# Down panels six pairs behind, up products around the turn of x2, merge sums ahead of low parts

**Profile.** One profiled execution on the slowest core, in us unless ns is written; L12 is line 12 of the kernel. 1 busy time (PEld: TensorE's weight loads), 2 busy tenths in 40 slices (PEclk: granted clock), 3 DMA queues, 4 the chain that ended last, 5 costly groups with the idle time before them and its releaser, 6 DMA issues.

```text
span 325.2 us, 5266 instructions; the slowest of 8 cores (317.5 to 325.2 us)
## 1 busy us (share of the span) xinstructions
PE 293.9 (90%) x1970; PEld 231.8 (71%) x1970; DVE 262.9 (81%) x475; ACT 193.0 (59%) x322; POOL 28.9 (9%) x38
## 2 busy tenths in 40 slices
PE   0459999899999989999999999889999999999944
PEld 0459995699848985355566755557999899999822
DVE  0555697986599999898987889994378999999984
ACT  0667896972385247476589687644255466667621
POOL 2001664060010110000000000000000000000001
PEclk9969999999999999999999999999699999999995
DMA  6999999880159923999598999999968999999401
GB/s 110 255 286 336 308 347 327 286 303 2 25 192 289 317 84 124 332 329 337 199 363 269 301 322 340 320 319 353 340 243 312 313 327 321 344 344 338 196 2 33
DMA packets 13273, 85.30 MB, mean 262 GB/s; under 512 B 1532, under 2 KB 1660, under 8 KB 3904
## 3 DMA queue, kind: packets, MB, share of 16 engines
q1 hardware_dynamic: 12760, 83.83, 78.0%
q0 software_dynamic: 272, 1.05, 1.0%
q10 hardware_dynamic: 216, 0.09, 0.2%
HBM read 84.70 MB, written 0.26 MB: 261 GB/s over the span
## 4 chain that ended last, share of the span: by engine, by line
PE 40%; DVE 38%; DMA 8%; issue 5%; ACT 4%; SPq 4%; ACTq 0%; DVEq 0%
DVE wlo L1040 20%; PE bank L1181 10%; PE bank L1183 9%; PE bank L1182 9%; DMA x<-x_rows 8%; DVE taps L1145 3%; DVE conv L1154 3%; PE bank L1415 2%; ACT whi L839 2%; PE bank L1221 2%; PE bank L1200 2%; DVE work L1082 2%; PE bank L1436 2%; DVE taps L1140 1%; PE bank L1228 1%
## 5 line engine op out<-in xcount | busy, mean ns | idle before, releaser
L1040 DVE TENSOR_TENSOR wlo<-raw,whi 128x1024 fp32r<-128x1024 f32 (+2 forms) x119 | 136.6, 1189 | 19.6 <-ACT whi L839 19.1
L839 ACT ACTIVATE whi<-raw 128x1024 fp32r<-128x1024 f32 (+2 forms) x120 | 116.4, 1022 | 8.6 <-DMA raw<-panel 5.0
L1228 PE MATMUL bank<-x_t,raw 128*128 128x66 f32 x352 | 55.2, 255 | 1.2 <-DVE x_t L967 0.6
L1228 PEld LDWEIGHTS bank<-x_t,raw 128*128 128x128 f32 x352 | 52.4, 194 | 1.7 <-issue 0.8
L1181 PE MATMUL bank<-whi,xn_hi 128*128 128x256 f32 x128 | 38.1, 297 | 16.0 <-DVE wlo L1031 12.4
L1181 PEld LDWEIGHTS bank<-whi,xn_hi 128*128 128x128 f32 x128 | 25.9, 202 | 16.5 <-issue 12.4
L1182 PE MATMUL bank<-whi,xn_lo 128*128 128x256 f32 x128 | 37.6, 293 | 0.0
L1183 PE MATMUL bank<-wlo,xn_hi 128*128 128x256 f32 x128 | 37.5, 293 | 0.0
L1181 PE MATMUL bank<-whi,xo_hi 128*68 128x512 f32 (+2 forms) x96 | 36.1, 380 | 0.0
L1182 PE MATMUL bank<-whi,xo_lo 128*68 128x512 f32 (+2 forms) x96 | 34.9, 367 | 0.0
L1183 PE MATMUL bank<-wlo,xo_hi 128*68 128x512 f32 (+2 forms) x96 | 34.9, 366 | 0.0
(11 more groups left out here) (210 smaller groups left out, 549.1 us busy)
## 6 DMA issues: line engine op xcount, KB each, us to landing
raw<-panel SPq DMA_DIRECT2D x71, 1024.0 KB, 9.9
raw<-panel SPq DMA_DIRECT2D x4, 512.0 KB, 13.0
x_tok<-x SPq DMA_DIRECT2D x4, 512.0 KB, 18.5
raw<-panel SPq DMA_DIRECT2D x2, 592.0 KB, 21.4
x_feat<-x_features SPq DMA_DIRECT2D x1, 1024.0 KB, 16.6
mem_feat<-mem_features SPq DMA_DIRECT2D x1, 1024.0 KB, 18.9
mem_tok<-mem POOLq DMA_DIRECT2D x1, 1024.0 KB, 11.1
x_feat<-x_features SPq DMA_DIRECT2D x2, 256.0 KB, 8.4
```

What stands on the lines that cost most here:

```text
L839: act.activation(whi[split_at[p] % N_SPLIT][:, sl], raw[place[p]][:, sl], ACT.Copy)\
L1040: dve.tensor_tensor(wlo[at][:, sl], raw[place[p]][:, sl], whi[at][:, sl], ALU.subtract)\
L1228: return pe.matmul(ps[:, c * UPR:(c + 1) * UPR], w[:, k, c * P:(c + 1) * P], x2_t[:, k, :], start=start, stop=stop)
```

**Timings so far.**

| What | us |
|---|---|
| median of 3 runs | 324.05 |
| lowest and highest | 323.15, 324.66 |
| profiled execution, span of the slowest core (core 7) | 325.2 |
| spans of the 8 cores in it | 317.5 to 325.2 |
| busy on that core: PE, DVE, ACT | 293.9, 262.9, 193.0 |
| low parts on DVE (L1040), 119 | 136.6 |
| high parts on ACT (L839), 120 | 116.4 |

**Reference program.**

```python
# D_MODEL = 1024, SEQ = 512, D_FF = 2816, one layer, float32
merged = gates[:, :, 0] * y_a + gates[:, :, 1] * y_b + gates[:, :, 2] * y_m
x = x + merged @ w_o                                  # "wo" panels; the result is x2
up = causal_dwconv(rmsnorm(x, g_ffn) @ w_up, conv_f_w)  # "up" panels, three taps
gate, val = jnp.split(up, 2, axis=-1)
return x + (jax.nn.silu(gate) * val) @ w_down         # "down" panels
```

**Change tried.** The lag of the down panels goes from 4 to 6 pairs. The first pair's product takes feature tiles 0 to 3 of both its panels before the turn of x2's second half and tiles 4 to 7 after it; four gate tiles of the second pair for each of its two column groups stand between. The turn moves behind the split and the first part of up 0. The low parts behind the last memory merge product and behind the wo products now follow those products' sums. The sum of squares and the row factors use the score banks with semaphores of their own, in place of turn banks, and come one step later.

```diff
@@ -58,7 +58,7 @@
 C_GATE = C_QM + 512
 QI_COLS = (IH * ID + ID + IH) // 2
 KI_AT = IH * ID - QI_COLS
-LAG = 4
+LAG = 6
 HL_A = 12
 DOWN = [(k, 2) for k in range(0, FT - 2, 2)] + [(FT - 2, 1), (FT - 1, 1)]
 N_COLUMNS = 3 * 2 * FT + 40
@@ -126,13 +126,17 @@
             continue
         if (kind, i) == ("wo", 3):
             add(("turn", ("x2", 0)))
-        if (kind, i) == ("up", 0):
-
+        if (kind, i) == ("up", 1):
             add(("turn", ("x2", 1)))
         if (kind, i) == ("qi", 0):
             add(("copy factors",))
+        low_last = []
         if p + N_SPLIT - 1 < len(panels) and not whole(panels[p + N_SPLIT - 1]):
-            add(("split", p + N_SPLIT - 1), ("split low", p + N_SPLIT - 1))
+            add(("split", p + N_SPLIT - 1))
+            low_last = [("split low", p + N_SPLIT - 1)]
+            if not ((kind, i) == ("wm", 1) or kind == "wo"):
+                add(*low_last)
+                low_last = []
         if kind == "up" and i % 2 == 1 and i > 1:
             add(("silu", i // 2 - 1))
         if kind in ("v", "km", "vm"):
@@ -174,13 +178,15 @@
             product("product", (kind, i), 0)
             if kind == "wm":
                 later(1 + i, ("turn", ("mg", i)))
+            add(*low_last)
         elif kind == "wo":
             product("product", ("wo", i % 2), i // 2)
+            add(*low_last)
         elif kind == "up":
             product("product", ("up", i // 2), i % 2)
-            if i == 0:
+            if i == 1:
                 add(("sum of squares",))
-            if i == 1:
+            if i == 2:
                 add(("row factors",))
             if i % 2 == 1:
                 j = i // 2
@@ -294,12 +300,11 @@
             turns.append(s[1])
         elif s[0] == "product" and s[1][0] == "up" and s[2] == 1:
             turns.append(s[1])
-        elif s[0] in ("key factors", "sum of squares", "row factors"):
+        elif s[0] in ("key factors",):
             turns.append((s[0],))
     turn_of = {key: n for n, key in enumerate(turns)}
     turn_reader_of = {"key factors": "act", "k": "act", "q": "act", "qm": "act", "km": "act", "qi": "dve", "u": "act", "b": "dve",
-                      "p": "act", "mg": "dve", "x2": "dve", "up": "act", "sum of squares": "dve",
-                      "row factors": "act"}
+                      "p": "act", "mg": "dve", "x2": "dve", "up": "act"}
     turn_reader = [turn_reader_of[key[0]] for key in turns]
 
 
@@ -446,6 +451,8 @@
             sem(f"ffn_norm_{s}") for s in ("gain", "hi", "lo", "sum", "mean", "pow", "rstd", "diag"))
         conv_done, silu_done, hid_done, h_hi, h_lo = (
             sem(s) for s in ("conv_done", "silu_done", "hidden_done", "hidden_hi", "hidden_lo"))
+        f_total, f_total_read, f_spread, f_spread_read = (
+            sem(f"ffn_{s}") for s in ("squares_summed", "squares_read", "factors_spread", "factors_read"))
         down_ready, dn_done, out_done = sem("down_ready"), sem("down_half_done"), sem("out_done")
         dve_step = sem("dve_step")
 
@@ -813,9 +820,8 @@
                     act.wait_ge(turn_ready, n + 1)
                     act.activation(rl[0:ID, 1, :], t_bank[n % 2][0:ID, :], ACT.Copy).then_inc(turn_read["act"], 1)
                 elif kind == "row factors":
-                    n = turn_of[step]
-                    act.wait_ge(turn_ready, n + 1)
-                    act.activation(row_r[:, :], t_bank[n % 2][:, 0:UPR], ACT.Copy).then_inc(turn_read["act"], 1)
+                    act.wait_ge(f_spread, 1)
+                    act.activation(row_r[:, :], s_bank[1][:, 0:UPR], ACT.Copy).then_inc(f_spread_read, 1)
                 elif kind == "silu":
                     j = step[1]
                     act.wait_ge(conv_done, 4 * j + 4)
@@ -1109,11 +1115,9 @@
                     dve.wait_ge(o_hi, group + 1)
                     dve.tensor_tensor(lo[:, :, :], four(o_bank[:, 0:4 * R], R), hi[:, :, :], ALU.subtract).then_inc(o_lo, 1)
                 elif kind == "sum of squares":
-                    n = turn_of[step]
-                    dve.wait_ge(turn_ready, n + 1)
-                    dve.tensor_reduce(f_stats[0:UPR, 2:3], t_bank[n % 2][0:UPR, 0:2], AX.X, ALU.add)\
-                       .then_inc(turn_read["dve"], 1)
-                    wait_turn_read(dve, n)
+                    dve.wait_ge(f_total, 1)
+                    dve.tensor_reduce(f_stats[0:UPR, 2:3], s_bank[0][0:UPR, 0:2], AX.X, ALU.add).then_inc(f_total_read, 1)
+                    dve.wait_ge(f_total_read, 1)
                     dve.tensor_scalar(f_stats[0:UPR, 3:4], f_stats[0:UPR, 2:3], 1.0 / D, EPS, ALU.mult, ALU.add)\
                        .then_inc(f_mean, 1)
                     dve.wait_ge(f_pow, 1)
@@ -1132,7 +1136,7 @@
                         [:, :, 2 * j:2 * j + 2].unsqueeze(3).to_broadcast([P, 2, 2, OWN])
                     rows = up_t[:, :].rearrange("p (s c t) -> p s c t", s=2, c=2)
                     dve.wait_ge(bank_ready, n + 1)
-                    wait_turn_read(dve, turn_of["row factors",])
+                    dve.wait_ge(f_spread_read, 1)
                     dve.tensor_tensor(four(up_t[:, :], UPR), four(ps[:, 0:4 * UPR], UPR),
                                       row_r[:, :].unsqueeze(1).to_broadcast([P, 4, UPR]), ALU.mult)\
                        .then_inc(bank_read["dve"], 1)
@@ -1238,6 +1242,14 @@
                 w = split_panel(first + 1)
                 for q in range(KD // 2):
                     k = part * KD // 2 + q
+                    if j == 1:
+
+                        gate = gate_tile(ps, 1, part, KD // 2 + q, False, (part, q) == (1, KD // 2 - 1))
+                        if k == KD - 1:
+                            gate.then_inc(panel_used, 1)
+                        last = product(tb[0:UPR, 0:COLS], (x2_hi[:, k, :], x2_lo[:, k, :]), [h[:, k, :] for h in w], k == 0,
+                                       k == KD - 1)
+                        continue
                     gate_tile(ps, j, part, 2 * q, q == 0, False)
                     pe.matmul(tb[0:UPR, 0:COLS], x2_hi[:, k, :], w[0][:, k, :], start=k == 0, stop=False)
                     gate = gate_tile(ps, j, part, 2 * q + 1, False, q == KD // 2 - 1)
@@ -1246,6 +1258,34 @@
                     pe.matmul(tb[0:UPR, 0:COLS], x2_lo[:, k, :], w[0][:, k, :], start=False, stop=False)
                     last = pe.matmul(tb[0:UPR, 0:COLS], x2_hi[:, k, :], w[1][:, k, :], start=False, stop=k == KD - 1)
                 return last
+
+            def first_pair(ps, tb, part):
+
+                p = panel_at["up", 0]
+                if part == 0:
+                    pe.wait_ge(raw_landed[place[p]], 16 * filled[p])
+                wait_piece(pe, panel_at["up", 1], part)
+                w = split_panel(panel_at["up", 1])
+                pe.wait_ge(f_gain, 2 * part + 2)
+                pe.wait_ge(f_lo, part + 1)
+                for k in range(4 * part, 4 * part + 4):
+                    gate_tile(ps, 0, 0, k, k == 0, False)
+                    pe.matmul(tb[0:UPR, 0:COLS], x2_hi[:, k, :], w[0][:, k, :], start=k == 0, stop=False)
+                    gate = gate_tile(ps, 0, 1, k, False, k == KD - 1)
+                    if k == KD - 1:
+                        gate.then_inc(panel_used, 1)
+                    pe.matmul(tb[0:UPR, 0:COLS], x2_lo[:, k, :], w[0][:, k, :], start=False, stop=False)
+                    last = pe.matmul(tb[0:UPR, 0:COLS], x2_hi[:, k, :], w[1][:, k, :], start=False, stop=k == KD - 1)
+                return last
+
+            def early_gates():
+
+                n, p = use_of["up", 1], panel_at["up", 2]
+                wait_bank_read(pe, use_before[n])
+                pe.wait_ge(raw_landed[place[p]], 16 * filled[p])
+                for c in range(2):
+                    for k in range(4):
+                        gate_tile(bank[product_bank[n]], 1, c, k, (c, k) == (0, 0), False)
 
             def do_product(key, part):
                 kind = key[0]
@@ -1318,24 +1358,11 @@
                     if j > 0:
                         tb = turn_bank(key)
                         last = up_pair(ps, tb, j, part)
-                    elif part == 0:
-
-                        p = panel_at["up", 0]
-                        pe.wait_ge(f_gain, 2)
-                        pe.wait_ge(raw_landed[place[p]], 16 * filled[p])
-                        for c in range(2):
-                            for k in range(4):
-                                gate_tile(ps, 0, c, k, (c, k) == (0, 0), False)
-                        do_turn(("x2", 1))
-                        pe.wait_ge(f_gain, 4)
-                        for c in range(2):
-                            for k in range(4, KD):
-                                last = gate_tile(ps, 0, c, k, False, (c, k) == (1, KD - 1))
-                        last.then_inc(panel_used, 1)
                     else:
-                        tb = turn_bank(key)
-                        pe.wait_ge(f_lo, 2)
```

(20 more changed lines are left out.)

**Estimate beforehand.** VectorE was taken to bind once down panels are interleaved. Tail and pairs -1.2 + 4.5 - 1.0 - 2.0 = +0.3, ring start +0.7, merge sums 0: 324.05 to 325.05, rounded to 325.0 us, range 322.2 to 327.2.

**After the run.** The kernel now needs 2.0% more time.

The changed kernel takes 332.05 us (median of 4, 330.65 to 332.67) where the kernel before takes 324.2 us (median of 4, 323.15 to 324.66). The recorded ratio is 1.0204, with a 95% interval of 1.013 to 1.0278; the two medians by themselves give 1.0242, inside it. So the kernel is slower, by 1 to 3%. In the profiled executions all eight cores became slower: 325.5 to 329.9 us after, 317.5 to 325.2 us before.

A forecast was written before the change was run, and what follows sets the result against it.

The forecast's parts named there:

- The gain in the pairs: Ring of up pairs: lag six leaves two more intervals without a down panel, last convolution 1.2 us earlier.
- The two panels' low parts: Tail: low parts of two down panels, 2.27 us each on VectorE, stand behind the last convolution, +4.5 us together.
- fills the waiting: Tail: the added work takes up VectorE's waiting for ScalarE, giving 1.0 us back.
- The return from TensorE's last products: Tail: of 3.0 us of half-clock down products behind VectorE's last part, 2.0 us come back; about 1 us stays.
- The risk that was named: Tail: a long run of down products at half clock, 2 to 3 us more; slower by over 0.5% had chance 0.30.
- The merge sums: Memory merge: sums come about 2.3 us sooner, but the same low parts and wo's second product still precede; counted 0.
- At x2's turn +0.7 us: Start of the ring: gate records on TensorE and a 2.27 us low part on VectorE stand ahead, partly filling idle time.
- The rival's condition: x2's turn: early product halves keep the clock full, pair 0 ends 2 us sooner, 322.0 us; faster by over 0.5%: 0.22.

**Why the prediction was wrong.**

The forecast was 325.0 us with 322.2 to 327.2, and nearly no change; the time is 332.05 us, 7.85 us more than before. The main cause is the longer tail behind the last up pair: with six pairs of lag in place of four it grows from 8.1 to 14.1 us, 6.1 us more, where 1.5 us more were forecast. With the lag alone changed the tail was 13.94 us and the kernel's time 1.0208 of before; with all but the lag changed the tail was 8.65 us, of the same range as before. The second cause is x2's turn (the transposes of x2's halves and the work around them), 2.55 us longer where 0.7 us were forecast; with all but the lag changed the kernel's time was still 1.0133 of before.

**The gain in the pairs was right.** Two intervals without a down panel were to save 1.2 us; from the first to the 11th row scaling it went from 73.23 to 72.02 us.

**The two panels' low parts, 4.5 us behind the last convolution, were right as work.** VectorE's rows in the tail hold them at 2.27 us each.

**The step that failed: "fills the waiting".** The tail's waiting for ScalarE, about 1.0 us, was to be filled by the two panels. VectorE's rows hold 1.51 us of it before, and with the lag of 6 it grew to 2.35 us. ScalarE's rows come one behind the other: the last SiLU waits 4.66 us for the convolution, and the high parts of the down panels stand behind it; then the hidden product's high part waits 1.68 us for VectorE, and the next high parts stand behind that. A low part can't fill a gap when its own high part comes later than the gap. With SiLU and hidden product moved behind the next high parts, at the lag of 6, the tail fell from 13.94 to 10.86 us.

**The return from TensorE's last products was mis-sized.** Of 3.0 us of down products behind VectorE's last part 2.0 us were to come back; 0.78 us did on the cores compared, because before only 1.67 us passed from VectorE's last low part to the first output sum (2.10 us on the slowest core), and 0.89 us with the lag of 6. And one small low part took 1.78 in place of 0.68 us beside GpSimd's, +1.10 us, which was not in the sum at all. So the tail grew, on two cores that kept the clock at the turn, by 4.54 + 0.84 + 1.10 - 0.78 = 5.70 us (the first term is the two panels' low parts, the second the longer waits), in place of 4.5 - 1.0 - 2.0 = 1.5 us.

**The risk that was named is not the cause, but the next limit.** The forecast named a long tail of down products at half clock, 2 to 3 us more. With the lag of 6 and the low parts of two panels cut to 8 columns a piece the tail fell by 2.77 us (1.10 us of it because the small low part was no longer slowed), so VectorE set the end. At the 11.17 us that were left TensorE ran without a gap from its first product in the tail on, eight of its products 0.43 us apart.

**The merge sums were not free.** The forecast was 0, and right for the merge itself: between the two halves' low parts lie 10.04 us before and after. But the same rule moved the low part behind wo's sums. There VectorE had 3 us free ahead of x2's first sum; now it idles, and 2.35 us of low part stand between the sum and the gains. x2's second sum comes 1.2 us later. With this order alone changed, the stretch up to the first row scaling took 18.95 us in place of 18.25 us with the clock held, 0.7 us more.

**At x2's turn +0.7 us were forecast; with the merge sums' part about +2.6 us came.** The stretch from the merge's low part to the first row scaling went from 18.25 to 20.80 us. The low part of the next pair's panel, moved ahead of the turn's gains, was named but thought to be partly covered. It isn't: it waits for a high part that ScalarE copies only after x2's squares, so VectorE first idles 1.74 us and then takes 2.36 us. Put behind the turn, it gave 1.14 us back. With 0.7 us for the sums' order, another 0.7 us is left with the split first pair and the early gates. TensorE now waits 1.45 us for the low part of x2's first half, which was no wait before, but no run tests that alone, so this part of the cause stays open.

**The rival's condition came true without its gain.** The way to a faster kernel was that the granted clock stays full through the turn. On the profiled core it did, 1.00 in place of 0.66, and the stretch took 20.79 us beside 20.97 us at half clock: the new order had used up what the clock gave. There was also less to win than the slowest core showed: before, six of the eight cores kept the clock at the turn and took 18.2 to 18.3 us.

The Trainium skill, "TensorE: Matmul & The Clock Gate", section "What's actually happening", says that the throttled state is the default and that activity releases it. The traces agree in the direction: with the lag of 6, after 4.13 us without a product in the tail, the next products came 0.43 us apart with a granted clock of 0.52 (310 to 312 us), and later 0.23 us apart with 1.00 (312 to 318 us).

**What to carry to other kernels.**

Work that is moved into a tail fills its gaps only if all its inputs are ready ahead of the gap; look at what stands ahead of them in the other engine's queue, not only at the gap. A producer whose own input is the last result (here SiLU and the hidden product) belongs behind work that is already possible. When the slowest core changes between two runs, compare the same marks on all cores: on the slowest cores alone (20.97 and 20.79 us) the 2.55 us at the turn would not have shown.

**What was not expected of the hardware.**

VectorE's subtraction of 128x512 takes 0.68 us, but 1.78 us when it started 0.4 us after GpSimd's own subtraction of the same shape (GpSimd 314.54 to 316.18, VectorE 314.94 to 316.72 us, on core 7 with the lag of 6 alone). VectorE ended 0.54 us after GpSimd, as if held until GpSimd was nearly done. With the last SiLU and the hidden product queued later, VectorE started first, at 313.19 ahead of 313.33 us, and took 0.68 us. The Trainium skill, "SBUF — State Buffer", section "SBUF: two separate sides", says that the pair of ports which VectorE and GpSimd share is taken as an exclusive lock, also by a VectorE operation with two SBUF inputs when GpSimd's operation reads SBUF, and that the second to start is blocked. By that rule, the trace agrees: the one that started second paid.

How often the clock falls at x2's turn differs between profiles whose order up to there is the same. In the kernel before and in the three with only the tail changed (the lag of 6 alone, with two low parts cut, with the SiLU later) it fell on two, five, one and three of eight cores. With the sums ahead of the low parts alone it fell on five of eight (first stretch 21.7 us, 18.95 us otherwise), in the full change on one, with the lag of 4 in it on two, and with the low part behind the turn on none. So these counts don't show that the new order keeps the clock. What makes one core fall and another not was not tested.
